# Hybrid decoder layer on eight cores: memory and stick-breaking attention moved ahead of branch-gate projections in the filler between delta-rule steps

## The edit

Order of the filler and the number ahead of each step.

No instruction is added or removed. `mem_scores` and what follows it stand ahead of gate pieces that were ahead of them, and the gate pieces move back. The counts in `FILLED` place more items beside the steps of the first tile of 128 tokens (third row of the list) and fewer after. Ahead of `sb_out` there are now five pieces of `gate_sb` and `gate_gdn` (four and one) where there were six, and `sb_out` stands ahead of `inv_P(2, 0)`, where it stood ahead of `gdn_vT(2)`: one gate piece and the steps `inv_P(2, 0)`, `gdn_kT(2)`, `gdn_read(1, 1)`, `inv_X(2, 1)` and `gdn_update(1, 1)` are now behind it. The slots of units are assigned by a rule that counts the dense pieces ahead of `sb_out`, so the assignment can shift by one piece. The order of the stream is the same.

```diff
@@ -146,17 +146,17 @@
 FILLER = ["sbk"] * 16 + ["sbv"] * 16 + [
-    "z", "own_gram", "sbk_sums", "z", "q_sums", "sbk_norms", "q_norms", "gate_sb", "mem_scores", "gate_sb",
-    "mem_norm", "mem_T", "mem_out", "sb_scores", "gate_sb", "sb_exps", "gate_sb", "gate_gdn", "sb_soft",
-    "sb_suffix", "gate_gdn", "sb_out", "gate_gdn", "gate_gdn", "br_sb", "br_sb"]
+    "z", "own_gram", "sbk_sums", "z", "q_sums", "sbk_norms", "q_norms", "mem_scores", "gate_sb", "mem_norm", "mem_T",
+    "gate_sb", "mem_out", "sb_scores", "gate_sb", "sb_exps", "gate_sb", "sb_soft", "sb_suffix", "gate_gdn", "sb_out",
+    "gate_gdn", "gate_gdn", "gate_gdn", "br_sb", "br_sb"]
 
 FILLED = [
     0, 5, 1, 0, 0, 3, 2, 2, 2, 1, 3,
     3, 0, 9, 1, 1, 1, 1, 0, 1,
-    0, 1, 2, 1, 0, 1, 3, 1, 0, 0, 0, 0,
-    1, 2, 1, 1, 1, 1, 0, 1, 0, 0, 1, 0,
-    0, 1, 0, 0, 0, 1, 0, 1, 0, 0, 0, 0,
-    0, 0, 1, 0, 0,
+    0, 1, 2, 1, 1, 1, 1, 1, 1, 1, 1, 0,
+    1, 1, 1, 1, 1, 1, 0, 1, 0, 0, 0, 0,
+    0, 1, 0, 0, 0, 1, 0, 1, 0, 1, 0, 0,
+    0, 0, 0, 0, 0,
 ]
```

## The program it belongs to

```python
h = rms_norm(x, norm1_g)                       # x: 512 x 1024, f32
proj = h @ w_in                                # gdn q|k|v, z, a, b, sb q|k|v, mem q, 3 branch gates
o_gdn = gated_delta_rule_chunked(q, k, v, g, beta)      # 4 heads of 128, chunks of 64, serial state
o_gdn = rms_norm(o_gdn) * silu(z);   y_gdn = o_gdn @ w_br_gdn
o_sb  = stick_breaking_attention(sq, sk, sv);  y_sb = o_sb @ w_br_sb     # 4 heads of 128, causal
p     = softmax(qm @ km.T * scale);  o_mem = p @ vm;  y_mem = o_mem @ w_br_mem   # 256 memory tokens
mix = sigmoid(gate_gdn) * y_gdn + sigmoid(gate_sb) * y_sb + sigmoid(gate_mem) * y_mem
x = x + mix @ w_o
x = x + square(relu(rms_norm(x) @ w_up)) @ w_down       # d_ff = 4096
```

## The kernel as it stood

| | |
|---|---|
| time before, median of 3 | 413.7 us |
| the three times | 389.55, 413.7, 428.81 us |
| span of the profiled execution, slowest core | 385.9 us |
| spans of the 8 cores in it | 378.4 to 385.9 us |
| median span of die 0, of die 1 | 382.4 us, 382.1 us |
| granted TensorE clock, mean of each core | 0.967 to 0.987 |
| PE, DVE, ACT, POOL busy | 347.1, 179.9, 110.4, 64.9 us |
| read from HBM | 82.33 MB |

### One profiled run, no edit

The page is one execution under the profiler, slowest core; times in us unless marked ns, Lnnn a source line. Parts: engine busy times, 40 slices in busy tenths (PEclk is TensorE's granted clock), DMA queues, the critical chain, the costliest instruction groups (busy, mean ns, idle before and its releaser), DMA issues.

```text
span 385.9 us, 4527 instructions; the slowest of 8 cores (378.4 to 385.9 us)
## 1 busy us (share of the span) xinstructions
PE 347.1 (90%) x1796; PEld 226.5 (59%) x1796; DVE 179.9 (47%) x373; ACT 110.4 (29%) x177; POOL 64.9 (17%) x33
## 2 busy tenths in 40 slices
PE   0696987999999999889999999999998699999964
PEld 0585854666658268767879769578675233333311
DVE  0658993107762955887672574463253511100100
ACT  2355770513443043634130221811312010100100
POOL 1356951333231013405000000000000000000000
PEclk9998796999999699999998999999999999999998
DMA  6993362058366364031208994353499999999993
GB/s 170 309 330 119 110 239 88 19 210 301 127 217 217 110 261 175 2 109 26 84 0 293 316 399 193 115 212 110 151 317 346 336 349 350 348 347 342 351 355 138
DMA packets 12581, 82.89 MB, mean 215 GB/s; under 512 B 1552, under 2 KB 1680, under 8 KB 3216
## 3 DMA queue, kind: packets, MB, share of 16 engines
q1 hardware_dynamic: 12560, 82.60, 61.7%
HBM read 82.33 MB, written 0.26 MB: 214 GB/s over the span
## 4 chain that ended last, share of the span: by engine, by line
PE 70%; DVE 12%; DMA 10%; issue 3%; ACT 3%; POOL 1%; SPq 0%; DVEq 0%; ACTq 0%
PE dense L643 17%; PE dense L568 8%; DMA mixers<-in_stream 8%; PE dense L569 7%; PE dense L570 7%; PE mixer L652 7%; PE mixer L643 4%; DMA small<-in_params 2%; PE dense L615 2%; PE mixer L904 2%; PE mixer L887 2%; PE mixer L824 2%; PE mixer L650 2%; DVE slab_G L1441 1%; DVE slab_G L1442 1%
## 5 line engine op out<-in xcount | busy, mean ns | idle before, releaser
L551 POOL TENSOR_TENSOR w_lo<-ring,w_hi 128x1024 fp32r<-128x1024 f32 x24 | 59.0, 2461 | 112.8 <-ACT w_hi L969 112.8
L568 PE MATMUL dense<-hT,w_hi 128*128 128x512 f32 x96 | 40.5, 422 | 0.0
L569 PE MATMUL dense<-hT,w_hi 128*128 128x512 f32 x96 | 38.3, 399 | 0.0
L570 PE MATMUL dense<-hT,w_lo 128*128 128x512 f32 x96 | 38.2, 398 | 0.0
L969 ACT ACTIVATE w_hi<-ring 128x1024 fp32r<-128x1024 f32 (+1 forms) x25 | 25.6, 1023 | 31.8 <-PE dense L570 21.0
L643 PE MATMUL dense<-late_ring,slab_G 128*64 128x512 f32 x136 | 30.8, 596 | 2.7 <-DMA late_ring<-in_stream 2.7
L652 PE MATMUL mixer<-slab_G 128*128 128x128 f32 x192 | 27.6, 295 | 2.3 <-DVE slab_G L1495 2.3
L652 PEld LDWEIGHTS mixer<-slab_G 128*128 128x128 f32 x192 | 24.6, 203 | 7.2 <-issue 4.3
L643 PE MATMUL dense<-mixers,slab_G 128*64 128x512 f32 x104 | 23.6, 597 | 2.0 <-DMA mixers<-in_stream 1.8
L568 PEld LDWEIGHTS dense<-hT,w_hi 128*128 128x128 f32 x96 | 18.6, 194 | 9.1 <-issue 5.4
L643 PEld LDWEIGHTS dense<-late_ring,slab_G 128*64 128x64 f32 x136 | 9.3, 137 | 21.4 <-issue 16.7
(11 more groups left out here) (265 smaller groups left out, 555.6 us busy)
## 6 DMA issues: line engine op xcount, KB each, us to landing
ring<-in_stream SPq DMA_DIRECT2D x33, 1024.0 KB, 6.8
late_ring<-in_stream SPq DMA_DIRECT2D x27, 1024.0 KB, 11.5
mixers<-in_stream SPq DMA_DIRECT2D x13, 1024.0 KB, 15.6
slab_G<-in_x SPq DMA_DIRECT2D x4, 512.0 KB, 13.4
ring<-in_stream SPq DMA_DIRECT2D x3, 512.0 KB, 6.2
slab_G<-in_mem SPq DMA_DIRECT2D x2, 512.0 KB, 8.3
const<-in_consts SPq DMA_DIRECT2D x1, 680.0 KB, 17.6
x_own<-in_x SPq DMA_DIRECT2D x2, 128.0 KB, 19.2
```

What stands on the lines that cost most here:

```text
L551: pool.tensor_tensor(low, raw, high.bitcast(F32), ALU.subtract).then_inc(S["low"], 1)
L568: pe.matmul(dst, lhs[0], rhs[0], start=first, stop=False)
L569: pe.matmul(dst, lhs[0], rhs[1], start=False, stop=False)
L570: return pe.matmul(dst, lhs[1], rhs[0], start=False, stop=last)
```

## Expected

TensorE was taken to bound the kernel where the change acts; -4 us of weight waits and about 0 from the delta rule gave 409.5 us, 1% faster, with a range of 390 to 418 us.

## Measured

Run time went up by 1.6%.

The kernel became slower: 1.016 times the time before (95% interval 1.0116 to 1.0204), medians 415.64 us against 412.18 us over six executions each. The ratio is taken over the executions in which neither die ran slow, two of the six after (395.77 and 395.37 us; the fastest before took 389.55 us), and the medians over all. On a second chip the same pair gave 1.0125 (1.0056 to 1.0193). In the profiled execution after, cores 4 and 5 ran long stretches at a granted clock of 0.81 (81 us at a time on core 4), which no core did before, so what follows compares cores whose mean granted clock was 0.96 or more.

What follows compares the result with a forecast made beforehand.

Steps and rivals of the forecast that it cites:

- The step that failed first: In the changed stretch, TensorE's work stays the same, so only short delta-rule waits come or go: plus or minus 1 us.
- the sum: Over the whole kernel: -4 us of weight waits and about 0 from the delta rule, 1% of the time.
- The rival that was named ahead: First tiles' packed attention and stick-breaking's chain: TensorE waits 0.7 us at eight places, 418 us; no chance of its own given.
- The second step that failed: In the weight stream: five slots free some 8 us earlier, stream forward 4 to 6 us, 4 us less weight waits.
- the lead that was forecast: At stick-breaking's output: the five slots the mixers hold come free some 8 us earlier.
- the step from free slots to a stream brought forward: At the load queue: 8 us more of a busy queue bring the stream forward by about 4 to 6 us.

## Afterwards

### Why the prediction was wrong

**The main cause of the loss is a wait of TensorE for VectorE that the change laid bare.** The memory scores need the query norms first. Before, one gate piece and three delta-rule steps stood between; after, only one step is left, at a place where VectorE is in the middle of two chains of small instructions, 5.4 us long together. TensorE waits 3.2 us there on each of the six cores without a stretch at a granted clock of 0.81, and on five of them, and on four of eight in a second execution, its granted clock then falls to 0.50.

Two measures show what this costs: the median span of the cores with a mean granted clock of 0.96 or more, and the stretch that was changed, from the stick-breaking key sums to the transpose ahead of the delta rule's branch, as a median over the cores of one execution. On one chip the whole change raised them by 5.7 us and, over the 96.1 us of the kernel before (traced on another chip), by 7.5 us. Moving just the memory scores ahead of that one gate piece and two of the steps in the kernel before cost 4.5 and 5.8 us; putting the memory stages back in the change left 1.2 and 2.2 us. Turning the two norms, with TensorE's order untouched, shortened the wait to 1.2 us, left no drop behind it on any of eight cores and gave back 3.7 us of the first measure and 2.5 us of the second; the time of the slowest core did not get better with it, 1.0137 times the kernel before.

**The step that failed first:** the prediction said that the change "can only save or add short waits of the delta rule", plus or minus 1 us. The changed stretch took 5.9 us more on core 0, 96.1 to 102.0 us, and 10.0 us more on cores 2 and 7, 96.1 to 106.1 us. The prediction reasoned that the work is the same and TensorE is busy. But a busy TensorE in the profile before only says that the old order covered every wait. For each item moved, the question is what it waits for at its new place, and this one waits for VectorE. The fall of the clock behind a wait was in no term of the sum either.

The rival that was named ahead, delta-rule steps left bare by items packed closer, exists too: new waits of 0.8, 0.9 and 0.7 us, of which 0.8 and 0.7 us stay with the memory stages put back. It is the smaller part by these waits. It had been put at some 0.7 us at eight places; that is 5.6 us and would give 419 us, not the 418 us stated. A second drop of the clock, late in the delta rule, came on three of the six cores after the change and on none of eight before. It came twice on five of eight cores with the norms turned, and on none with the memory scores' move alone, which points to the rest of the change; what sets it off and what it costs was not separated.

**The second step that failed** was the gain: slots free some 8 us sooner, the stream 4 to 6 us forward, 4 us less waiting for weights. After the change the loads into the slots that stick-breaking attention frees were issued 4.3 us sooner on core 0, counted from the key sums, since the new waits took part of the lead. TensorE's waits for weights in the tail, from the end of the stretch to the end of the kernel, only went from 5.2 to 4.6 us, and the tail from 84.6 to 84.1 us. A longer lead would not have helped: with the memory stages put back in the change these loads went out 7.9 us sooner, which is the lead that was forecast, and the waits for weights were 6.1 us and the tail 85.9 us. What fails is the step from free slots to a stream brought forward. The 15 slots fill up, and then the load queue waits until TensorE has read a unit: for 13.1 us at a time ahead of the changed kernel's tail, while the DMA's share fell to 0.49. In all three kernels 53 of the 76 loads were issued when the tail began, the last two 2.7 to 2.8 and 1.0 to 1.1 us ahead of it, so the lead was gone by then. Why the tail differs by about a microsecond either way between these orders stays open.

**What held:** TensorE bounds the stretch, no work was added, and the time stayed within 2%. The direction did not: 1% faster was forecast, 1.6% slower was measured. The measured median of 415.64 us lies inside the stated 390 to 418 us, which is luck of the width and speaks for no step of the argument: the executions' own spread was taken for the spread of the change.

### What to carry to other kernels

When an item of a hand-made order moves, list what it waits for at its new place and read in the timeline what that engine is doing then; unchanged work on a busy engine says nothing about the new order. Chains of tiny VectorE instructions are worth keeping filler behind: here some 0.2 us passed from one to the next, with 16 elements a row as with 2. Earlier loads only pay where there are slots for them: read what the load queue waits for between the release and the place of need before counting a gain.

### What was not expected of the hardware

A single wait of 3.2 us was enough for the granted clock to fall to 0.50 (1.2 GHz) on some cores and not on others running the same program: on 13 of the 22 cores without a disturbed clock there, in three executions of two kernels. With only the memory scores moved ahead of the gate piece in the kernel before, such a drop of 6.8 us cost 3.3 us beyond the wait itself: 102.8 us for the stretch on a core that had it, 99.5 us on one that had not, both with the same drop of 3.4 us at the key sums. With the wait at 1.2 us none of eight cores showed it there.

In every kernel the clock also falls at the key sums (L725), 32 products with a single column each, though TensorE is busy with them by its records: on core 0 before from 3.8 us after their start, for 3.4 us, and on core 3 from 2.4 us after it, for 6.8 us. Where the drop lasted 6.8 us the whole stretch took 97.7 us instead of 96.1. VectorE's instructions on 128x2 elements followed each other at the same 0.2 us as those on 128x16.
